# A block product with seven multiplications in place of eight: the input product of one FFN

### Which function is being tuned?

```python
def swiglu(h, w_in, w_out):
    gt, up = jnp.split(h @ w_in, 2, axis=-1)
    return (jax.nn.silu(gt) * up) @ w_out

h = x * (1 + sc3) + sh3
x = layer_norm(DN_ALPHA * x + FFN_RES * gt3 * swiglu(h, ffn2_w_in, ffn2_w_out), ln3_g, ln3_b)
```

### What was edited?

In `f2b` the product of a hidden chunk is taken as a 2 by 2 block product: the weights are split into gate and up half and into the lower and upper half of the contraction, the tokens into two halves of 512 and the same halves of the contraction. By Winograd's form of Strassen's scheme seven block products of 4 matmuls give what eight gave. The products need four sums of weight blocks (for two chunks at a time, on VectorE, in bf16) and four sums of token blocks (once, on VectorE, during `o2a`). Partial sums stay in PSUM as far as they can; three of them are copied to SBUF by ScalarE on the way, and VectorE adds others to the copies. The layer norm steps of group A are taken in every second chunk. The buffers are placed anew: weight sums in the staging buffer `XS` and in `VS`, token sums in `VS`, the tail's first weights in `hA`. For that the last two conditioning blocks (16 and 17) are loaded and multiplied in `mb` instead of `f2a`, and the residual rows of `mb` pass through `poolw`, `mean_sb` and `rstd_sb` instead of `XS`. The tail's weights and rows are loaded later than before.

The diff, cut to its core (left out: the bank index of the layer norm as a parameter, and the tail's squares written to `VS` instead of `hA`):

```diff
@@ -189,8 +189,51 @@
         s1, s2 = mean_sb[:, 0:512], rstd_sb[:, 0:512]
         cms, crs = mean_sb[:, 512:512 + NM], rstd_sb[:, 512:512 + NM]
         rflat = ring[:, :, :].rearrange("p s n -> p (s n)")
-        wsl = [VS[:, i * 2816:(i + 1) * 2816] for i in range(3)] + [rflat[:, i * 2816:(i + 1) * 2816] for i in range(5)]
+        hflat = h_t["a"][:, :, :].rearrange("p c n -> p (c n)")
+        tsqv = VS[:, 2816:2816 + KC * 192].rearrange("p (c n) -> p c n", n=192)
+        kn = lambda a, n: a.rearrange("p (k n) -> p k n", n=n)
+        mslot = [poolw[:, :, :, :].rearrange("p a b n -> p (a b n)").bitcast(F32), mean_sb[:, 0:NP], rstd_sb[:, 0:NP]]
+
+        def wsums(base):
+            return [{i: kn(base[:, (i - 1) * 1024:i * 1024], 256) for i in (1, 2, 3, 4)},
+                    {1: kn(base[:, 4176:5200], 256), 4: kn(base[:, 5200:6224], 256),
+                     2: kn(VS[:, 6264:7288], 256), 3: kn(VS[:, 7288:8312], 256)}]
+
+        wsum = {"f2b": wsums(xs_bf)}
+        snap = {"s16": [scr[0][:, 0:522], scr[0][:, 522:1044]], "s167": [scr[1][:, 0:522], scr[1][:, 522:1044]],
+                "s1": [poolw[:, :, :, :].rearrange("p a b n -> p (a b n)").bitcast(F32)[:, 0:522],
+                         cwv[:, :, :].rearrange("p g n -> p (g n)").bitcast(F32)[:, 0:522]]}
         xsl = XS[:, :, :].rearrange("p s n -> p (s n)")
+
+        class Quad:
+
+
+            def __init__(self, g, hh, tbuf, xb, yb, cb):
+                self.H = (NP + SW if g.s else NP) // 2
+                self.nh = len(yb)
+                self.w = self.H // self.nh
+                self.hh, self.xb, self.yb, self.cb = hh, xb, yb, cb
+                H, W = self.H, 2 * self.H
+                self.W = W
+                self.b11, self.b12 = hh[:, 0:4, 0:H], hh[:, 0:4, H:W]
+                self.b21, self.b22 = hh[:, 4:8, 0:H], hh[:, 4:8, H:W]
+                self.t1, self.t2, self.t4 = [kn(tbuf[:, i * 2088:i * 2088 + 4 * H], H) for i in range(3)]
+                self.t3 = self.b12
+
+            def bank(self, banks):
+                return ps[:, banks[0]:banks[0] + self.nh, 0:self.w]
+
+            def snap(self, name, u):
+                return snap[name][u % 2][:, 0:self.H]
+
+            def split(self, a):
+                return a.rearrange("p (t n) -> p t n", n=self.w)
+
+        QB = Quad(GB, h_t["b"], VS, ([0], [1]), [2], [3])
+
+        def wblock(v):
+
+            return v[:, 0:4, 0:256], v[:, 4:8, 0:256], v[:, 0:4, 256:512], v[:, 4:8, 256:512]
 
         def chunk(base, g, c):
@@ -249,6 +292,12 @@
         def sx_buf(n):
             return VS[:, 0:2 * KC * n].bitcast(F32).rearrange("p (c n) -> p c n", n=n)
 
+        ADA_MB = {("b", 5): 16, ("a", 1): 17}
+
+        def paced(st, u):
+
+            return u < 2 or u % 2 == 0 or st == "f2b" and u == FC - 1
+
         GATE = {2: 0.5 / ALPHA, 5: 0.5 / ALPHA, 8: 0.5 / ALPHA}
         UORD = (6, 0, 4, 2, 7, 1, 5, 3)
         SLAST = {"o1a": "1a", "o1b": "1b", "ma": "2a", "mb": "2b", "o2a": "3a"}
@@ -282,6 +331,18 @@
@@ -413,6 +475,82 @@
                             ins.then_inc(*P.mark(("gu", st, j, b), *([("hi", key)] if jj and b else [])))
                         hook(j)
 
+            def winograd(g, q, st, ln, hook):
+
+                def prod(u, n, banks, left, right, start):
+                    jj = u % 2
+                    ins = None
+                    for k in range(4):
+                        for i, b in enumerate(banks):
+                            ins = e.matmul(ps[:, b, 0:q.w], left[:, k, jj * 128:(jj + 1) * 128], right[:, k, i * q.w:(i + 1) * q.w],
+                                           start=(start and k == 0), stop=(k == 3), skip_group_check=not start)
+                    more = []
+                    if n == 4:
+                        more.append(("hi" if jj else "lo", (st, u // 2)))
+                    ins.then_inc(*P.mark(("p", st, u, n), *more))
+
+                def quarters(u):
+                    return wblock(wv((st, u // 2), KC, 512))
+
+                def p1(u):
+                    wsig((st, u // 2), 0).wait_ge(e, (st, u // 2))
+                    if u == 0:
+                        for k in range(4):
+                            h_ready(g, ln, k)
+                    take(q.xb[u % 2], V, ("m1", st, u))
+                    prod(u, 1, q.xb[u % 2], quarters(u)[0], q.b11, True)
+
+                def p2(u):
+                    wsig((st, u // 2), 1).wait_ge(e, (st, u // 2))
+                    if u == 0:
+                        for k in range(4, 8):
+                            h_ready(g, ln, k)
+                    take(q.cb, V, ("c11", st, u))
+                    prod(u, 2, q.cb, quarters(u)[1], q.b21, True)
+
+                def p3(u):
+                    V.wait_ge(e, ("c22", st, u))
+                    V.wait_ge(e, ("S", st, u // 2, 4))
+                    prod(u, 3, q.yb, wsum[st][(u // 2 + 1) % 2][4], q.b22, False)
+
+                def p4(u):
+                    A.wait_ge(e, ("s167", st, u))
+                    V.wait_ge(e, ("T", st, 4))
+                    prod(u, 4, q.xb[u % 2], quarters(u)[3], q.t4, False)
+
+                def p5(u):
+                    V.wait_ge(e, ("S", st, u // 2, 1))
+                    V.wait_ge(e, ("T", st, 1))
+                    take(q.yb, V, ("c12", st, u))
+                    prod(u, 5, q.yb, wsum[st][(u // 2 + 1) % 2][1], q.t1, True)
+
+                def p6(u):
+                    A.wait_ge(e, ("s1", st, u))
+                    V.wait_ge(e, ("T", st, 2))
+                    V.wait_ge(e, ("S", st, u // 2, 2))
+                    prod(u, 6, q.xb[u % 2], wsum[st][(u // 2 + 1) % 2][2], q.t2, False)
+
+                def p7(u):
+                    A.wait_ge(e, ("s16", st, u))
+                    V.wait_ge(e, ("T", st, 3))
+                    V.wait_ge(e, ("S", st, u // 2, 3))
+                    prod(u, 7, q.xb[u % 2], wsum[st][(u // 2 + 1) % 2][3], q.t3, False)
+
+                for u in range(FC + 1):
+                    if u < FC:
+                        p1(u)
+                    if u > 0:
+                        p5(u - 1)
+                        hook(u - 1)
+                        p4(u - 1)
+                    if u < FC:
+                        p6(u)
+                    if u > 0:
+                        p3(u - 1)
+                    if u < FC:
+                        p2(u)
+                        p7(u)
+
             def h_ready(g, ln, k):
                 if ln == "0a":
                     (A if k in (1, 4, 6) else V).wait_ge(e, ("h", ln, k))
@@ -512,6 +650,8 @@
                             bg.step(2)
                         take_group(1, g, V, ("gm", st, name, oc))
                         proj(yk, 1, g, cc, rhs, before, order, [("gy", st, name, oc)], cc == 3)
+                        if st == "mb" and (name, oc) in ADA_MB:
+                            ada(ADA_MB[name, oc], direct=xs_bf[:, 0:SLOT])
                         bg.step(2 if oc else 3)
 
             def mixer(st, g, ln):
@@ -630,16 +771,14 @@
             mixer("mb", GB, "1b")
             bg.add(ln_stats(GB, "2b", GB.tiles))
 
-            def hook_f2a(j):
+            def hook_f2a(u):
                 bg.step(1)
-                if j in (4, 9):
-                    ada(16 + j // 9)
 
             ffn_in(GA, "f2a", "2a", hook_f2a)
             bg.drain()
             ffn_out(GA, "o2a", "f2a", lambda oc: None)
             bg.add(ln_stats(GA, "3a", GA.tiles))
-            ffn_in(GB, "f2b", "2b", lambda j: bg.step(1))
+            winograd(GB, QB, "f2b", "2b", lambda u: bg.step(1) if paced("f2b", u) else None)
             bg.drain()
             tail(GB, "t", "f2b")
@@ -691,6 +830,33 @@
                         V.wait_ge(e, ("fe", j - 6))
                     act(P3(z, g), pb(0, g), AF.Silu, ("z", st, j))
                     hook(j)
+
+            def winograd(q, st, behind, hook):
+                for sig, key in behind:
+                    sig.wait_ge(e, key)
+
+                def take_snap(name, n, free, u):
+                    P.wait_ge(e, ("p", st, u, n))
+                    if u >= 2:
+                        V.wait_ge(e, (free, st, u - 2))
+                    act(q.split(q.snap(name, u)), q.bank(q.xb[u % 2]), AF.Copy, (name, st, u))
+
+                def silu(name, ready, z, u):
+                    V.wait_ge(e, (ready, st, u))
+                    act(q.snap(name, u), q.snap(name, u), AF.Silu, (z, st, u))
+
+                for u in range(FC + 1):
+                    if u < FC:
+                        take_snap("s1", 1, "m1", u)
+                    if u > 0:
+                        hook(u - 1)
+                    if u < FC:
+                        take_snap("s16", 6, "hid", u)
+                    if u > 0:
+                        silu("s16", "c12", "z12", u - 1)
+                    if u < FC:
+                        take_snap("s167", 7, "hid", u)
+                        silu("s1", "c11", "z11", u)
@@ -897,7 +1063,7 @@
             for oc in range(KC):
```

(165 more changed lines are left out.)

8 lines of the change are left out of this document (4 added, 4 removed).

### What did one profiled run look like?

The page is one execution under the profiler, slowest core; times in us unless marked ns, Lnnn a source line. Parts: engine busy times, 40 slices in busy tenths (PEclk is TensorE's granted clock), DMA queues, the critical chain, the costliest instruction groups (busy, mean ns, idle before and its releaser), DMA issues.

```text
span 1557.2 us, 23882 instructions; the slowest of 8 cores (1546.8 to 1557.2 us)
## 1 busy us (share of the span) xinstructions
PE 1478.2 (95%) x9252; PEld 857.5 (55%) x9322; DVE 693.7 (45%) x950; ACT 483.4 (31%) x699; POOL 134.3 (9%) x251
## 2 busy tenths in 40 slices
PE   1999999999999999999999999999999999999995
PEld 1666666444444567766654654445666665444455
DVE  0243324565212466772377676246531134441256
ACT  1221112243112374571137455114431111421124
POOL 2011111110010000000000000000100001001000
PEclk9999999999999999999999999999999999999998
DMA  9999989979667686554558855456698465578312
GB/s 199 161 166 190 202 179 192 178 143 223 127 101 165 137 212 190 153 122 92 108 129 196 222 139 116 97 119 139 134 184 159 72 127 101 114 169 141 77 62 96
DMA packets 95007, 227.00 MB, mean 146 GB/s; under 512 B 10880, under 2 KB 36224, under 8 KB 94720
## 3 DMA queue, kind: packets, MB, share of 16 engines
q0 software_dynamic: 37104, 124.11, 48.8%
q1 hardware_dynamic: 57216, 99.22, 20.5%
q10 hardware_dynamic: 576, 2.14, 0.4%
HBM read 299.64 MB, written 40.11 MB: 218 GB/s over the span
## 4 chain that ended last, share of the span: by engine, by line
PE 81%; DMA 9%; DVE 3%; ACT 3%; issue 2%; SPq 1%; POOL 0%; DVEq 0%; ACTq 0%; POOLq 0%
PE ps L327 73%; PE ps L581 4%; DMA ring<-ffn_w_in 4%; DMA VS<-R 4%; PE ps L463 3%; DMA XS<-tp_dr 1%; DVE VB L941 1%; DVE VB L944 1%; PE ps L344 1%; ACT L651 1%; ACT scr L651 1%; ACT rstd_sb L651 1%; DVE R L941 0%; DMA wp_dr<-mean_sb 0%; SPq L1616 0%
## 5 line engine op out<-in xcount | busy, mean ns | idle before, releaser
L327 PE MATMUL ps<-hB,ring 128*128 128x512 bf16 x2000 | 446.5, 381 | 16.1 <-ACT scr L651 7.7
L327 PE MATMUL ps<-hA,ring 128*128 128x348 bf16 x2880 | 433.8, 310 | 4.1 <-ACT scr L651 2.0
L327 PE MATMUL ps<-R,ring 128*128 128x348 bf16 (+1 forms) x2230 | 381.9, 331 | 8.5 <-DMA ring<-ffn_w_in 7.8
L327 PEld LDWEIGHTS ps<-hA,ring 128*128 128x128 bf16 x2880 | 277.9, 97 | 153.5 <-issue 6.1
L327 PEld LDWEIGHTS ps<-hB,ring 128*128 128x128 bf16 x2048 | 200.2, 98 | 255.6 <-issue 21.8
L327 PEld LDWEIGHTS ps<-R,ring 128*128 128x128 bf16 x2240 | 218.3, 98 | 166.0 <-issue 8.7
L941 DVE TENSOR_TENSOR R<-ps,scr 128x1024 bf16<-128x1024 f32 (+2 forms) x108 | 123.8, 1152 | 407.7 <-PE ps L327 354.1
L651 ACT ACTIVATE scr<-ps 128x1024 f32<-128x1024 f32 (+1 forms) x132 | 136.0, 1031 | 533.4 <-PE ps L327 522.4
L651 ACT ACTIVATE scr<-VB 128x1044 f32<-128x1044 f32 (+3 forms) x56 | 51.5, 919 | 312.0 <-DVE VB L944 119.8
L944 DVE SCALAR_TENSOR_TENSOR VB<-ps,modT,XS 128x1024 f32<-128x1024 f32 (+4 forms) x56 | 54.8, 981 | 94.5 <-PE ps L327 65.1
L941 DVE TENSOR_TENSOR VB<-VB,mean_sb 128x512 f32<-128x512 f32 (+4 forms) x90 | 82.1, 913 | 0.2 <-issue 0.2
(11 more groups left out here) (160 smaller groups left out, 871.5 us busy)
## 6 DMA issues: line engine op xcount, KB each, us to landing
ring<-ffn_w_in POOLq DMA_DIRECT2D x88, 512.0 KB, 10.5
ring<-w_in POOLq DMA_DIRECT2D x40, 512.0 KB, 8.6
ring<-ffn_w_out POOLq DMA_DIRECT2D x48, 352.0 KB, 7.6
ring<-w_ada POOLq DMA_DIRECT2D x32, 512.0 KB, 10.5
XS<-tp_dr SPq DMA_DIRECT2D x48, 288.0 KB, 4.8
tp_dr<-VS SPq DMA_DIRECT2D x32, 288.0 KB, 9.5
XS<-x_b SPq DMA_DIRECT2D x16, 512.0 KB, 9.0
VS<-R SPq DMA_DIRECT2D x128, 64.0 KB, 6.2
```

The source lines that it names most:

```text
L327: ins = e.matmul(o, lt, rt[:, c0:c0 + n], start=(k == 0), stop=(k == nk - 1))
```

### How long did it take before?

| what | before |
|---|---|
| time, median of 3 runs | 1558.43 us |
| the profiled execution's own time | 1558.75 us |
| span of its slowest core (the others from 1546.8 us) | 1557.2 us |
| TensorE busy (PE) | 1478.2 us, 95% |
| VectorE busy (DVE) | 693.7 us, 45% |
| ScalarE busy (ACT) | 483.4 us, 31% |
| GpSimd busy (POOL) | 134.3 us, 9% |
| chain of work that ended last | TensorE 81%, DMA 9%, VectorE 3%, ScalarE 3% |
| granted TensorE clock, mean of the slowest core | 0.991 |

### What did the forecast say?

VectorE was to set the pace in some 18 chunks at about 6.4 us, the rest at 6.1, plus 2 us of emptying: 142 us for the stage, a gain of about 10 us, so 1,548 us (1,541 to 1,558).

### Faster or slower?

The edit hardly moved the run time (-0.44%).

| | before | after |
|---|---|---|
| time, median of 20 runs of each | 1560.67 us | 1553.59 us |
| ratio, with its 95% interval | | 0.9956 [0.9937, 0.9974] |
| the profiled execution's own time | 1558.75 us | 1553.45 us |
| span of its slowest core | 1557.2 us | 1551.9 us |
| from the first matmul of group A's FFN 2 to the input product of group B | 238.9 us | 237.4 us |

The account below looks back on a forecast made before the run.

Parts of the forecast that it names:

- forecast at 142 us: Second group's input product of the second FFN: some 18 chunks at about 6.4 us, the rest 6.1, 2 us of emptying.
- 18.9 us of saved matmuls: Same stage: seven products for eight leave 616 of 704 matmuls; 88 × 0.215 us less, a floor of 6.02 us a chunk.
- VectorE sets the pace in some 18 chunks at about 6.4 us: Same stage: added VectorE work of 6.0 to 6.1 us a chunk, as long as TensorE's floor, was expected to run slower.
- the slice in which VectorE had been busy for 18.72 of 20 us: Profile window of the kernel before, taken as VectorE's densest; the ground for putting some 18 chunks at about 6.4 us.
- 2 us of emptying: Same stage: 2 us added to the time of the chunks, within the 142 us.
- ScalarE was named as bearing added work: Same stage: what is added was said to lie on VectorE and ScalarE; only VectorE's operations were given times.
- I count nothing: Conditioning blocks moved to an earlier mixer stage, residual buffers and the tail's later weight loads: no time given to any.
- The way to the other side: Same stage: weight sums at about 1.2 us, VectorE 14 to 15 us per chunk pair, kernel near 1,570 us; slower by over 2%: 0.03.

### Why the prediction came out near, and which terms were wrong

The forecast was 1,548 us (1,541 to 1,558), about 10 us faster; measured were 1,553.6 us, 0.9956 [0.9937, 0.9974] of before, about 6.9 us faster (4.1 to 9.8 us by the interval). The direction and the source of the gain were right. The stage was forecast at 142 us and took 149.3 us; what the forecast said would limit it, VectorE in the steady chunks, was not what cost most. The forecast also placed the stage at 1,318 to 1,470 us. On the slowest core of the kernel before it ran from 1,306.3 to 1,460.7 us, nearly as long, so that nothing hangs on this.

**The main cause.** The gain is what is left of 18.9 us of saved matmuls. With eight products and all else of the change, the stage took 154.5 us and the kernel 0.9996 [0.9984, 1.0007] of before; with seven, 149.3 us. So the seven products brought 5.2 us net. The other 13.7 us went into new waits of TensorE, a lower clock behind one of them and small steps, the largest part at the entry of the stage. The kernel before has 704 × 0.215 = 151.4 us of matmuls there and 1.4 us of waits. The kernel after has 616 × 0.215 = 132.4 us, and then:

- 6.5 us at the entry, where TensorE has one product to do before it needs a copy from ScalarE, and ScalarE waits for VectorE to end the stage before; and some 2.6 us more, in which three products and a part of the fourth ran at 1.2 GHz instead of 2.4 GHz (1.66 to 1.71 us and 1.00 us instead of 0.86);
- 2.7 us in the fourth chunk, while ScalarE loads a table and takes a logarithm and an exponential ahead of a copy, and 0.6 us for VectorE;
- about 2.6 us of small steps in the middle: a pair of chunks took 12.37 us where TensorE's own floor is 12.04 us, over eight pairs.

That is 147.4 us; the rest, 1.9 us, is layer norm statistics and the drain, about as much as in the kernel before (1.7 us). Two of these were taken away by themselves. With ScalarE's first copies put into free buffers and ahead of its work for the stage before, and one set of weight sums a chunk later, the wait of 6.5 us was gone, the clock stayed full there, and the stage took 145.1 us in the mean: of the 9.1 us at the entry 4.2 came back, and in that run's trace VectorE held TensorE a little later and the clock of six cores fell later on. With the logarithm and the exponential left out, the wait of 2.7 us was gone and it took 146.2 us. The small steps are read from the trace; no run took them away, and what causes them is not shown.

That the total came out near is in part luck. The forecast had left out 12.4 us of waits and lost clock, and had put about 4 us too much on VectorE's pace. With that term at its measured size and all else the same it would have given some 138 us for the stage.

**"VectorE sets the pace in some 18 chunks at about 6.4 us": this step failed.** Sixteen chunks in the middle took 6.19 us in the mean, half of a pair of 12.37 us, against TensorE's floor of 6.02 us, so that the term cost some 2.6 us and not 7. The forecast added up durations: ten operations of 0.68 to 0.69 us, 2.7 us of weight sums and 2.55 us of layer norm, 12.1 us a pair. It put the chunk higher still by the slice in which VectorE had been busy for 18.72 of 20 us, which it took for the densest. That reading was wrong; an earlier slice of the kernel before was denser (window; then busy us of TensorE, its weight loads, VectorE, ScalarE and GpSimd, the clock, the DMA share and GB/s):

```profile
780.00:800.00 20.00, 19.95 (x129) 12.41 (x129) 19.48 (x26) 5.37 (x5) 2.12 (x4) 1.00 0.74 180
```

And an operation that waits for nothing begins before the profiled end of the one ahead of it. The timeline of VectorE in the kernel after:

```profile
1356.52 0.68 DVE L1107 TENSOR_TENSOR R<-ps,cwv 128x512 bf16<-128x512 f32 x1
...
1357.12 0.68 DVE L1107 TENSOR_TENSOR scr<-scr,ps 128x512 f32<-128x512 f32 x1
...
1357.71 0.68 DVE L1107 TENSOR_TENSOR poolw<-poolw,ps 128x512 f32<-128x512 f32 x1
```

They begin 0.60 us apart. By starts a pair needs about 10 × 0.60 + 2.6 (weight sums) + 2.6 (layer norm) = 11.2 us of VectorE, less than TensorE's 12.04: TensorE's own floor sets nearly the whole pace there. The Trainium skill, Vector Engine (DVE) Microarchitecture Reference, section 5.2 (Measured stream behaviour on trn2), gives 1.0417 ns per column and about 75 ns per instruction for operations back to back, which makes an estimate of 0.61 us for 512 columns. This trace's 0.60 us agrees.

**"2 us of emptying" stood for both ends of the stage: the missing term.** The end cost little; the entry cost 6.5 us and the lower clock. The old stage hid the same wait behind 6.9 us of matmuls that needed no other engine; the new one has one product (0.86 us) in its place. The forecast looked at the steady chunk and at no boundary. The clock was full throughout the stage in the kernel before (1.00) and 0.74 to 0.83 in its first 20 us in the kernel after, on every core. Its two levels show in the starts of the matmuls, 0.216 us and about 0.427 us apart at 512 columns. The Trainium skill, TensorE: Matmul & The Clock Gate, "Wait — 56ns, not 53.3ns?", gives 215.7 and 426.7 ns for these. The trace agrees.

**ScalarE was named as bearing added work and given no term.** It cost 2.7 us in the fourth chunk, where 3.5 us of a table load, a logarithm and an exponential stood ahead of the copy that TensorE needed. With the logarithm and the exponential left out the wait was 0.2 us and the stage 3.1 us shorter.

**"I count nothing" for the rest: two small terms, of opposite sign.** Moving the conditioning blocks shortened the stretch from group A's FFN 2 to this stage by 1.5 us (238.9 to 237.4 us), while the stretch ahead did not visibly grow (it ended at 1061.5 us before and 1060.9 us after, in the mean; with 1059.9 to 1062.4 us in the other runs, a growth of 1 us would not show). One of the two blocks now lies ahead of a wait for ScalarE in the mixer, which is 1.3 us long behind it and was 2.1 us. The later row loads lengthened the tail by 1.6 us in the mean (96.5 to 98.1 us): seven loads for its third part were issued ahead of a row that its first part needed. With these seven issued later, the tail was 96.6 us on every core. So 5.2 + 1.5 - 1.6 = 5.1 us, by the profiles and in the mean over the cores; the executions' own times, those of the slowest core, differ by 5.3 us.

**The way to the other side**, weight sums at the f32 rate of 1.2 us, did not occur: they took 0.69 us and began about 0.6 us apart. That VectorE is close to the limit was right in another way: with the layer norm steps in every chunk instead of every second, so that some chunks had a step and four weight sums, the same work took 163.6 us in this stage, more than the eight products' 154.5 us.

### What carries over to other kernels?

When a stage gets a chain through other engines (copy, add, copy) in place of long independent accumulations, cost its first chunk by itself: what do those engines still owe to the stage before, and how many matmuls can be issued until then. Budget an engine near its limit by the starts of its operations in a timeline, and by chunk, not by the sum of durations over the stage. Work that is put ahead of an existing wait of TensorE can cost little: here 0.96 us of it shortened the wait behind it by 0.8 us. Loads moved late can queue behind loads of less urgency.

### What did the runs show of the hardware that was not expected?

- The same wait costs the clock on some cores and not on others. Around the wait of 2.7 us for ScalarE, some 30 us into the stage, the clock stayed full on all eight cores of the kernel after. With only the tail's rows loaded later, it fell there on four of eight (mean 0.91 from 20 to 40 us after the stage's beginning), and with the entry's wait shortened or gone on six of eight. With that wait gone, the stage took 145.2 to 145.7 us on the six and 143.8 and 144.0 us on the two others. What decides whether it falls is not shown, nor that taking the first wait away is what lets it fall at the second.
- With the layer norm in every chunk, TensorE's waits of 2.2 to 2.5 us for VectorE came with a granted clock of 0.86 to 0.92 in three windows of 20 us, so that the stage lost 15.6 us on the slowest core (14.3 us in the mean) with only some 10 us of new waits in its trace.
- A load of 96 KB that stood behind the last weight loads took 14.7 us to land in the median of seven; one row behind them held VectorE for 10.0 us:

```profile
DVE VB L1110 <- DMA XS<-xr2b: 10.0, 1, 10.0
```
